# A decoder layer on eight cores: FFN gates computed for 17 rows and spread through DRAM, and one reload moved ahead of a store

## The diff under test

Chunks 10 and 11 are computed with `siluT` (17 columns) as the stationary operand instead of twice with the two expanded forms in `siluTe`; DVE adds the bias on 17 partitions; SyncE stores the 17 rows to DRAM and reads them back, row 0 to all partitions of `gate2` and rows 1 to 16 to eight partitions each of `gate_s`. The waits around PE's banks for these chunks go. Apart from that, the reload of FFN input 2 is issued in position 15 ahead of that position's x1 store, where it stood in position 16 behind that position's store.

```diff
+    g2d = nc.dram_tensor("g2d", [17, D], F32, kind="Internal").ap()
...
+            def spread_gate(c):
+
+                cols = slice((c % 2) * 512, (c % 2) * 512 + 512)
+                e.wait_ge(s_ada, ADA_NO[c])
+                e.dma_start(out=g2d[:, cols], in_=mtmp[0:17, :]).then_inc(d_g2d, 16)
+                e.wait_ge(d_g2d, 16 * (c - 9))
+                e.dma_start(out=gate2[:, cols], in_=g2d[0:1, cols].broadcast_to([128, 512])).then_inc(d_gate, 16)
+                e.wait_ge(s_txr, SMP)
+                for t in range(8):
+                    e.dma_start(out=gate_s[t:128:8, cols], in_=g2d[1:17, cols]).then_inc(d_gate, 16)
...
+                if p + 1 == PREP_FOR[2]:
+                    load_xa(2)
...
-                for q in (1, 2):
-                    if p == max(PREP_FOR[q - 1] + 1, PREP_FOR[q] - 1):
-                        load_xa(q)
+                for c in ADA_IN.get(p, ()):
+                    if c // 2 == 5:
+                        spread_gate(c)
+                if p == PREP_FOR[0] + 1:
+                    load_xa(1)
...
-                for n, grp in enumerate((1, 0)):
-                    if c // 2 == 5:
-                        e.wait_ge(s_ada, ADA_NO[c - 1] - (c % 2 if n == 0 else 0))
-                        if n:
-                            e.wait_ge(s_gl, p)
...
+            def ada_rows(c, b):
+
+                wa = ring[c % NSLOT].rearrange("p (k n) -> p k n", k=8)
+                e.wait_ge(d_ring[c % NSLOT], 16 * (c // NSLOT + 1))
+                for k in range(8):
+                    ins = e.matmul(out=bank(b)[0:17, :], lhsT=siluT[:, k, :], rhs=wa[:, k, :], start=(k == 0), stop=(k == 7))
+                ins.then_inc(s_adamm, 1)
...
                 if p > 1:
                     e.wait_ge(s_gl, p - 1)
                     e.wait_ge(s_gu, p - 1)
-                    if p - 1 in ADA_IN:
-                        e.wait_ge(s_ada, ADA_NO[ADA_IN[p - 1][-1]])
...
+                elif c // 2 == 5:
+                    cols = slice((c % 2) * 512, (c % 2) * 512 + 512)
+                    e.wait_ge(d_bg2, 16)
+                    if c == 11:
+                        e.wait_ge(d_g2d, 16)
+                    e.wait_ge(s_adamm, before + 1)
+                    e.tensor_tensor(out=mtmp[0:17, :], in0=bank(7)[0:17, :], in1=gate2[0:17, cols], op=ALU.add).then_inc(s_ada, 1)
...
+                if q == 0:
+                    e.wait_ge(d_gate, 18 * 16)
```

More of the change, by code:

```diff
@@ L92 @@
 for _c in range(12):
-    _n += 2 if _c // 2 in (2, 5) else 1
+    _n += 2 if _c // 2 == 2 else 1
     ADA_NO[_c] = _n
@@ L336, in build_nc @@
         d_y = [sem("d_y%d" % n) for n in range(2)]
+        d_g2d, d_gate = sem("d_g2d"), sem("d_gate")
         d_wga, d_wua = sem("d_wga"), sem("d_wua")
@@ L392, in gate_banks @@
         def gate_banks(c):
-            return {4: (5, 4), 5: (2, 3)}.get(c, (7, 5))
+            return {4: (5, 4), 5: (2, 3)}[c]
         def mix_bank(p):
@@ L697, in pe_program, with ada_gate @@
         def pe_program(e):
-            def ada_gate(c, p):
+            def ada_gate(c):
                 wa = ring[c % NSLOT].rearrange("p (k n) -> p k n", k=8)
@@ L869, in transpose_mix @@
                 if p + 1 in ADA_IN:
-                    c = ADA_IN[p + 1][-1]
-                    e.wait_ge(s_ada, ADA_NO[c] - (1 if c // 2 in (2, 5) else 0))
+                    e.wait_ge(s_ada, ADA_NO[ADA_IN[p + 1][-1]])
                 if p + 1 in KEYS_IN:
@@ L997, in pe_program @@
                     e.wait_ge(s_ex, 2 * (p - 1))
-                    ada_gate(4, p)
-                    ada_gate(5, p)
+                    ada_gate(4)
+                    ada_gate(5)
                     e.wait_ge(s_ada, ADA_NO[5])
@@ L1010, in pe_program @@
                     for c in ADA_IN.get(p, ()):
-                        if c // 2 in (2, 5):
-                            ada_gate(c, p)
+                        if c // 2 == 5:
+                            ada_rows(c, 7)
                         else:
@@ L1311, in ada @@
                 before = ADA_NO[c - 1] if c else 0
-                if c // 2 in (2, 5):
+                if c // 2 == 2:
                     cols = slice((c % 2) * 512, (c % 2) * 512 + 512)
[L1314 to L1322, removed]
+                    e.wait_ge(s_vec, 4)
+                    for n, (b, dst) in enumerate(zip(gate_banks(c), (gate_s, gate1))):
                         e.wait_ge(s_adamm, before + n + 1)
@@ L1326, in ada @@
                             e.wait_ge(s_ada, before + 1)
-                        e.tensor_tensor(out=dst[:, cols], in0=bank(b), in1=gate[:, cols], op=ALU.add).then_inc(s_ada, 1)
+                        e.tensor_tensor(out=dst[:, cols], in0=bank(b), in1=gate1[:, cols], op=ALU.add).then_inc(s_ada, 1)
+                elif c // 2 == 5:
[5 more added lines that the diff above has]
+                    e.tensor_tensor(out=mtmp[0:17, :], in0=bank(7)[0:17, :], in1=gate2[0:17, cols], op=ALU.add).then_inc(s_ada, 1)
                 else:
@@ L1598, in dve_program @@
                 for c in ADA_IN.get(p, ()):
-                    if c // 2 != 5:
-                        ada(c)
+                    ada(c)
                 if early:
@@ L1608, in dve_program @@
                     gating_weights(wsTs_sb, 1, d_wsTs, s_wss)
-                for c in ADA_IN.get(p, ()):
-                    if c // 2 == 5:
-                        ada(c)
                 if p + 1 < NPOS:
```

## The computation

```python
def _adaln(c, w_ada, b_ada):
    mod = jax.nn.silu(c) @ w_ada + b_ada
    return jnp.split(mod[:, None, :], 6, axis=-1)      # shift1 scale1 gate1 shift2 scale2 gate2

def _post(x, f, gate, g, b):
    return _layer_norm(ALPHA * x + gate * f, g, b)
...
yp = _post(yp, mix, mp[2], ln1_g[l], ln1_b[l])
yp = _post(yp, _ffn(_modulate(yp, mp[3], mp[4]), w_gate[l], w_up[l], w_down[l]),
           mp[5], ln2_g[l], ln2_b[l])
```

## Baseline

| what | value |
|---|---|
| times of three runs | 873.17, 975.77, 997.54 us |
| profiled execution, its own time | 873.73 us |
| its span, slowest of 8 cores (862.4 to 871.8) | 871.8 us |
| PE busy | 783.3 us (90%) |
| DVE busy | 430.4 us (49%) |
| ACT busy | 336.4 us (39%) |
| GpSimd busy | 255.4 us (29%) |
| chain that ended last | PE 67%, DMA 11%, DVE 7%, issue 5% |

### Its profile

One profiled execution on the slowest core, in us unless ns is written; L12 is line 12 of the kernel. 1 busy time (PEld: TensorE's weight loads), 2 busy tenths in 40 slices (PEclk: granted clock), 3 DMA queues, 4 the chain that ended last, 5 costly groups with the idle time before them and its releaser, 6 DMA issues.

```text
span 871.8 us, 15379 instructions; the slowest of 8 cores (862.4 to 871.8 us)
## 1 busy us (share of the span) xinstructions
PE 783.3 (90%) x5161; PEld 435.9 (50%) x5161; DVE 430.4 (49%) x912; ACT 336.4 (39%) x581; POOL 255.4 (29%) x348
## 2 busy tenths in 40 slices
PE   0267989998899896999999999999999999999995
PEld 0223445544454453555546654665466546654872
DVE  3311476767676776542355325532653165316416
ACT  2134668887686886523202310231023102210210
POOL 1413268766666755542010001000100010001001
PEclk9996999999999999899999999999999999999998
DMA  9999949991239992499714001400140013002201
GB/s 148 153 170 188 147 91 176 189 184 52 89 108 182 184 215 63 115 194 204 123 57 161 1 1 60 159 1 1 64 155 2 1 66 128 1 1 73 74 2 48
DMA packets 49110, 87.83 MB, mean 101 GB/s; under 512 B 9973, under 2 KB 30165, under 8 KB 49002
## 3 DMA queue, kind: packets, MB, share of 16 engines
q0 software_dynamic: 34128, 37.49, 31.3%
q1 hardware_dynamic: 14906, 49.37, 17.2%
HBM read 105.99 MB, written 20.32 MB: 145 GB/s over the span
## 4 chain that ended last, share of the span: by engine, by line
PE 67%; DMA 11%; DVE 7%; issue 5%; ACT 4%; POOL 4%; DVEq 0%; SPq 0%; POOLq 0%; ACTq 0%
PE ps L951 17%; PE ps L924 16%; PE ps L928 16%; PE ps L736 7%; DMA RX<-w_up 3%; DMA W<-w_in 3%; PE ps L889 3%; DMA RX<-xp 2%; PE ps L709 2%; DVE RX L1446 1%; DVE ps L1442 1%; DMA expsink<-sinks 1%; PE ps L781 1%; POOL RX L589 1%; DMA x1d<-RX 1%
## 5 line engine op out<-in xcount | busy, mean ns | idle before, releaser
L1191 ACT ACTIVATE sg<-ps 128x384 f32<-128x384 f32 (+1 forms) x132 | 62.2, 472 | 330.9 <-PE ps L924 330.9
L1471 DVE TENSOR_TENSOR RH<-sg,ps 128x384 bf16<-128x384 f32 (+1 forms) x132 | 70.0, 531 | 174.1 <-PE ps L928 134.1
L951 PE MATMUL ps<-W,RH 128*128 128x512 bf16 x704 | 152.9, 379 | 0.0
L736 PE MATMUL ps<-W,RH 128*128 128x512 bf16 (+1 forms) x552 | 123.5, 376 | 7.1 <-ACT RH L1076 4.3
L951 PEld LDWEIGHTS ps<-W,RH 128*128 128x128 bf16 x704 | 68.8, 98 | 82.4
L549 POOL TENSOR_SCALAR rsP<-mvP 128x1 f32<-128x1 f32 x17 | 14.6, 861 | 292.4 <-DVE mvP L1274 286.0
L924 PE MATMUL ps<-RH,RX 128*128 128x384 bf16 (+1 forms) x528 | 93.1, 320 | 1.3 <-DMA RX<-w_up 0.8
L928 PE MATMUL ps<-RH,RX 128*128 128x384 bf16 (+1 forms) x528 | 92.4, 318 | 0.0
L928 PE MATMUL ps<-RH,WA 128*128 128x384 bf16 (+1 forms) x528 | 91.9, 317 | 0.0
L924 PE MATMUL ps<-RH,WA 128*128 128x384 bf16 (+1 forms) x528 | 91.9, 317 | 0.0
L736 PEld LDWEIGHTS ps<-W,RH 128*128 128x128 bf16 x552 | 54.2, 103 | 64.4 <-issue 25.3
(11 more groups left out here) (170 smaller groups left out, 983.9 us busy)
## 6 DMA issues: line engine op xcount, KB each, us to landing
RX<-w_ada POOLq DMA_DIRECT2D x12, 1024.0 KB, 24.5
RR<-x1d SPq DMA_DIRECT2D x24, 512.0 KB, 3.4
x1d<-RX SPq DMA_DIRECT2D x17, 512.0 KB, 7.2
yp<-RR SPq DMA_DIRECT2D x15, 512.0 KB, 2.7
RX<-xp SPq DMA_DIRECT2D x12, 512.0 KB, 6.2
xa<-x1d SPq DMA_DIRECT2D x10, 512.0 KB, 4.9
W<-w_down POOLq DMA_DIRECT2D x1, 3584.0 KB, 34.7
WA<-w_gate POOLq DMA_DIRECT2D x1, 2816.0 KB, 27.6
```

Of the source, the lines that this page charges most:

```text
L736: ins = e.matmul(out=out[:, 0:w], lhsT=hT[:, k, :], rhs=w_in_sb[:, k, c0:c0 + w], start=(k == 0), stop=(k == 7))
L951: ins = e.matmul(out=bank(b + half), lhsT=hidT[:, f, t * 128:(t + 1) * 128], rhs=wd_sb[:, f, half * 512:(half + 1) * 512], start=(f == 0), ...
L1191: e.activation(out=sg[:, (f % 2) * 384:(f % 2) * 384 + N], in_=bank(2 * (f % 2))[:, 0:N], func=AF.Silu).then_inc(s_si, 1)
L1471: e.tensor_tensor(out=hidT[:, f, 0:N], in0=sg[:, (f % 2) * 384:(f % 2) * 384 + N], in1=bank(2 * (f % 2) + 1)[:, 0:N], op=ALU.mult).then_in ...
```

## A guess before measuring

The prediction took PE, working almost without a break in the mixer's eighteen positions, as the bound. Savings of 3.6 us (matmuls) and 5.0 us (reload) made 8.6 of 873.2 us; it forecast 864.8 us, range 859 to 873.

## On the chip

The kernel now needs 1.7% more time.

The changed kernel is slower. The ratio is 1.0169, with a 95% interval of 1.0147 to 1.0191. The profiled execution has a span of 887.3 us on its slowest core against 871.8 us. All eight cores moved: 881.3 to 887.3 us, where they had taken 862.4 to 871.8.

What follows compares the result with a forecast made beforehand.

Steps and rivals of the forecast that it cites:

- The step that failed: Mixer's SyncE queue: added store, broadcast and strided copies go through while FFN weights stream in; gates wanted later, no cost counted.
- a saving of 8.6 us: Mixer's end: 3.6 us of matmuls plus 5.0 us of PE waiting, the FFN starting earlier by the whole.
- The way to the other side: Token loads held up behind the transfers some 8 us in each of two positions, 881 us; no separate chance given.
- a time within 2%: Whole kernel: chance 0.91 of a time within 2% of before, against 0.05 faster and 0.04 slower.
- DVE's additions off PE's path: Positions 12 and 13: four DVE additions on 128 partitions become two on 17, off PE's path.
- The reload's gain: Third FFN input, issued about 9 us earlier: all 5.0 us of PE's wait at the last position's transposes come back.
- The matmuls: Positions 12 and 13: eight gate chunk matmuls remain of sixteen, 1.8 us less in each position, 3.6 us in all.
- That the FFN's weights move along: First FFN group: the last w_up piece starts after the mixer's last stores land, so it moves earlier with them.

## Afterwards

### Why the prediction was wrong

**The main cause.** The change slowed the kernel because SyncE waits in its own program for a small store to land and then issues nine reads, and the token load of the next tile stands behind them. Added alone to the kernel before, the first chunk's transfers took it from 872.1 to 892.5 us (ratio 1.0224), with PE waiting 19.6 us in position 13; the whole change came to 1.0169. With the reads put off and the wait left in the changed kernel, PE waited 6.4 us there; with both put off this wait was gone, and with the first chunk's rows also in a tile of their own the kernel took 876.6 us where the changed one takes 890.5.

**The step that failed** is that the added transfers cost nothing since their data are wanted late: the sum held a saving of 8.6 us and no term for them. The prediction asked when the gates are needed, and not what stands behind the transfers in the queue. In the kernel before the token load of position 13 went out at 273.50 us, landed 10.1 us later, at 283.6, and DVE read it at 285.06: a slack of 1.5 us. After the change DVE had freed the buffer at 270.92 (270.23 + 0.69), and the load went out at 288.87, 18.0 us late; it took 16.4 us instead of 10.1, 6.3 more. So it landed at 305.3; issued at once and taking 10.1 us it would have landed at 281.0, 24.3 us earlier. DVE came to it at 285.3 and waited 20.1 us.

**The way to the other side** that the prediction named, token loads held up by 8 us in two positions and 881 us, was the right mechanism, sized at a third of what it did to one load. The next position's load was not held up: it went out at 312.48 us, 0.2 us after DVE had freed its buffer. The prediction gave 0.91 to a time within 2%; it came true by luck, with the opposite sign.

**What the 8 us left out** is the time that a transfer takes to land, for which SyncE waits: the store of 34 KB took 14.4 us to land, and the second one 15.9. In the same stretch a token load of 512 KB took 10. The DMA packets in the trace show where that time went. The x1 store of 512 KB had gone into the same queue 0.42 us earlier and landed at 274.58 us; the first packet of the small store started at 274.35, 7.9 us after its issue. Its 17 packets, one row of 2 KB each, then went one at a time, 96 ns each but 0.3 us or more apart, the last at 280.20, 5.9 us later; 0.6 us after that the store counted as landed. The first store goes like this on all eight cores, in every kernel here that has it. The DMA engines are full in this stretch (a share of 1.0 in the windows from 256 to 304 us); whether the rows would follow each other faster on idle ones, no run shows. The Trainium skill, "DMA: Bandwidth & Descriptors", in the section "Anatomy of one DMA — SWDGE (gpsimd) path", puts the fixed part of a transfer that GpSimd issues at about 2.0 us, most of it the confirmation that the data have landed. This store was issued by SyncE, and only 0.6 us of its 14.4 came behind its last packet.

**A second wait** was not foreseen. The prediction had DVE's additions off PE's path, but both chunks are staged in the same 17 rows, so DVE waits for the first store ahead of the second chunk, 5.5 us, and PE 3.8 us for DVE. With rows of its own for the first chunk the wait is gone.

**The reload's gain was right.** 5.0 us were forecast; alone it took the kernel from 873.7 to 867.5 us, 6.2 us, and the FFN started 6.1 us earlier.

**The matmuls were right, their worth was not shown in full.** A chunk's PE time fell from 3.61 to 1.90 us, 3.4 us in two positions. With the queue free and the staging rows apart, the FFN starts only 1.8 us earlier than with the reload alone (350.7 against 352.5), so about half of it reaches the end of the mixer. Both parts together gave 7.9 us at that mark where 8.6 were forecast. (8.6 from 873.2 is 864.6; the prediction wrote 864.8.) No kernel here with the gate chunks changed was faster than the kernel before: this one, the best of them, took 876.6 us against 872.1.

**That the FFN's weights move along** held as long as nothing was added to their stretch: with the reload alone the down projection started 8.4 us earlier in the median, for 6.1 at the FFN's start. With the reads put among them PE waited 11.9 us for w_up. Nor did it hold with the queue held up: with the reload moved the FFN starts at 373.4 us and the down projection at 443.2, with the reload left in place at 375.6 and 442.2.

### What to carry to other kernels

An engine's DMA queue is a program: before adding a transfer, look at what stands behind it, and never wait in it for a landing while loads that are due follow. The slack of those loads (landing to first use, 1.5 us here) is the budget. A store is not short because it is small: this one stood behind a large store of its own queue and then went row by row. A round trip through DRAM should be costed from the transfers of its own stretch, and its reads kept out of any other stretch in which the weights bind.

### What was not expected of the hardware

A store of 17 rows of 2 KB went as 17 packets one after another, some 0.3 us apart, and its first packet started no earlier than 3.4 us before the landing of the 512 KB store issued just ahead of it in the same queue.

The issue of a strided read of 16 rows took SyncE 0.53 to 0.58 us for the first five and 1.10 to 1.68 us for the last three; eight took 7.45 us.

After PE's 20 us of idleness the granted clock stood at 0.52 in the window of 304 to 320 us, near the lower of its two levels (1.2 of 2.4 GHz), and eight projection matmuls took 3.45 us at 316.20 against 1.89 before; from 320 to 360 us it was 1.00 again.

With the reads put off, cores 0, 1, 4 and 5 had a granted clock of 0.81, which is neither level, while PE was 96 to 100% busy on core 1, and these cores needed up to 0.44 us for a matmul of 512 columns that takes 0.38. It lasted some 160 us (309 to 470 us on core 1), and these cores took some 12 us more than the others. It came to pairs of cores: 0 and 1, and 4 and 5, while the other pair of each die kept 1.00 but for short falls to 0.5. The Trainium skill, "TensorE: Matmul & The Clock Gate", section "Seeing it yourself", tells of a peak-current limit at 13/16 of the clock that comes once three cores of a die run dense matmuls and takes the whole die. The trace agrees on the level, 0.81, and not on the whole die.

Over their whole run the four cores had a mean clock of 0.947 to 0.950. By that figure all four runs of this kernel had it, on four or six cores, and the kernel before had it too, on one pair in two of its twenty runs beside the experiments (889.1 and 889.6 us). So it does not belong to the changed kernels alone. What sets it off so much more often in one kernel than in the other stays open.
